# Hybrid decoder layer on eight cores: v of the first four tiles chunk by chunk in four banks, loads and casts dealt otherwise, and the last tile mixed ahead of the residual

## The diff under test

In the front, v of the four tiles goes to four banks (3, 4, 5, 6) in place of two used twice, and its products follow the chunks of the weight in steps, with the transposes of qkn and of tile 4 in between. The v casts move from ScalarE to VectorE, ScalarE squares into two buffers in turn, and tile 5 is scaled by GpSimd. ScalarE and GpSimd cast the weight of sg after the first exponentials, and GpSimd issues its two loads of the output weight there too. x of tiles 2 to 4 is loaded earlier between pieces, x of tile 6 later, behind the output weight; one staging slot is another. The qk products of tiles 0 to 2 go in chunks 0 to 5 and 6 to 7. A new function multiplies the identity with weights already there, into a bank whose content is not read: ten such products stand in the front and nine before the last output projection. In the last round VectorE normalizes and mixes tile 15 ahead of the residual of tile 14.

```diff
 LEAD = 4
-ACT_X = 6
+ACT_X = 5
 TAIL = NT - LEAD
...
 N_FRONT = len(W_FRONT)
-LATE_SLOTS = (0, 1, 2, 3, 4, 5, 6, 0, 1, 2, 3, 0)
+LATE_SLOTS = (0, 1, 2, 3, 4, 5, 6, 9, 0, 1, 2, 3)
 def piece_slot(n):
...
 def first_half_by(n):
-    return "act" if PIECES[n][:2] in ((0, C_SQ), (0, C_V), (0, C_SG)) else "dve"
+    return "act" if PIECES[n][:2] in ((0, C_SQ), (0, C_SG)) else "dve"
 def casts_done(n, engine):
...
         mT = [sb(f"mT{i}", [128, 8, 128], BF16) for i in range(2)]
+        sq_q = [sqj[:, 0:512], mT[0][:, :, :].rearrange("p c n -> p (c n)").bitcast(F32)]
+        sq_k = [sqj[:, 512:640], mT[1][:, 0:2, :].rearrange("p c n -> p (c n)").bitcast(F32)]
         gate_r, gate_s = gates[:, 0:512], gates[:, 512:1024]
...
         P_QK = [bank[0], bank[1], bank[2], bank[7]]
-        P_V = [bank[3], bank[4], bank[3], bank[4]]
+        P_V = [bank[3], bank[4], bank[5], bank[6]]
         P_SQ = [bank[5], bank[6], bank[0], bank[1]]
...
             return tile[:, :].rearrange("p (h f d) -> p h f d", h=8, f=2)
+        def n_square(f):
+            return f % 2 if f < LEAD else 0
         def wait_xn(engine, t):
...
                 sp.dma_start(out=rt[t % 4][:, :], in_=rope_d[t * 128:(t + 1) * 128, :]).then_inc(drt[t % 4], 16)
+            def load_piece(n):
+                matrix, c0, cols, first, chunks = PIECES[n]
...
+                src = (wout_d if matrix else win_d).rearrange("(c p) n -> p c n", p=128)
+                sp.dma_start(out=wslot[piece_slot(n)][:, :].rearrange("p (c n) -> p c n", c=chunks),
+                             in_=src[:, first:first + chunks, c0:c0 + cols]).then_inc(dw[piece_slot(n)], 16)
...
             load_x(1)
-            load_w(0, C_QK)
+            qk, out_ = pieces_of(0, C_QK), pieces_of(1, 0) + pieces_of(1, 512)
+            load_piece(qk[0])
             load_x(2)
+            load_piece(qk[1])
+            load_piece(qk[2])
+            load_x(3)
             load_rot(0)
-            load_x(3)
+            load_piece(qk[3])
             load_rot(1)
...
             load_w(0, C_SKV)
+            load_x(4)
             load_w(0, C_V)
-            load_x(4)
             load_w(0, C_RG)
...
             load_w(0, C_SG)
+            load_piece(out_[0])
             turn_x(LEAD + 1)
+            for n in out_[1:]:
+                load_piece(n)
             load_x(6)
-            load_w(1, 0)
             load_xr(0)
             load_rot(5)
-            load_w(1, 512)
             for t in range(NT):
...
                 ins.then_inc(done, 1)
-            def project_tiles(tiles, banks, c0, n, done):
+            def project_tiles(tiles, banks, c0, n, chunks, done):
                 for f in tiles:
                     wait_xT(pe, f)
-                for c in range(8):
+                for c in chunks:
                     last = [m for m in pieces_of(0, c0) if PIECES[m][3] <= c][-1]
...
                             ins.then_inc(done, 1)
+            def keep_busy(out, n):
+                for i in range(n):
+                    pe.matmul(out[:, :], ident[:, :], w_in_bf[:, 0, 0:512], start=True, stop=True)
             def proj_qk(f):
...
                 if t == 0:
-                    pe.wait_ge(a_vb, 3)
+                    pe.wait_ge(a_vb, 1)
                 if 0 < t <= TAIL:
...
                 if t == 0:
-                    pe.wait_ge(a_qnT, 2)
                     pe.wait_ge(a_vb, LEAD)
...
                 if t == 0:
-                    pe.wait_ge(a_qnT, 1)
+                    pe.wait_ge(a_vb, 3)
                 if 0 < t < TAIL:
...
                     pe.wait_ge(a_gs, t + 2)
-                if first and t + 1 == NT:
-                    pe.wait_ge(v_sT, 2 * NT)
                 for c in chunks:
...
             transpose_x(0)
+            wait_cast(pe, 0, 0)
+            keep_busy(P_QK[3], 1)
             transpose_x(1)
-            project_tiles([0, 1], P_QK, C_QK, 512, p_qk)
+            keep_busy(P_QK[3], 2)
+            project_tiles([0, 1], P_QK, C_QK, 512, range(0, 6), p_qk)
             transpose_x(2)
-            proj_qk(2)
+            keep_busy(P_QK[3], 2)
+            project_tiles([2], P_QK, C_QK, 512, range(0, 6), p_qk)
+            keep_busy(P_QK[3], 2)
+            project_tiles([0, 1, 2], P_QK, C_QK, 512, range(6, 8), p_qk)
             transpose_x(3)
+            keep_busy(P_QK[3], 3)
             proj_qk(3)
...
             pe.wait_ge(v_rot, 2)
-            project_tiles([0, 1, 2, 3], P_SQ, C_SQ, 512, p_sq)
+            project_tiles([0, 1, 2, 3], P_SQ, C_SQ, 512, range(8), p_sq)
             transpose_qk(2)
...
                 proj_skv(f)
-            pe.wait_ge(a_qkT, 4)
-            project_tiles([0, 1], P_V, C_V, 512, p_v)
+            pe.wait_ge(a_qkT, LEAD)
+            project_tiles([0, 1], P_V, C_V, 512, range(0, 2), p_v)
             transpose_qn(0)
+            project_tiles([0, 1], P_V, C_V, 512, range(2, 4), p_v)
             transpose_qn(1)
-            pe.wait_ge(a_vb, 2)
-            project_tiles([2, 3], P_V, C_V, 512, p_v)
+            pe.wait_ge(a_qnT, 1)
+            project_tiles([2], P_V, C_V, 512, range(0, 4), p_v)
             transpose_qn(2)
+            pe.wait_ge(a_qnT, 2)
+            project_tiles([3], P_V, C_V, 512, range(0, 4), p_v)
+            transpose_x(LEAD)
+            project_tiles([0, 1, 2, 3], P_V, C_V, 512, range(4, 6), p_v)
             transpose_qn(3)
-            transpose_x(LEAD)
+            project_tiles([0, 1, 2, 3], P_V, C_V, 512, range(6, 8), p_v)
             for t in range(TAIL):
...
                 out_part(t - 1, 1, ALL)
+            pe.wait_ge(v_sT, 2 * NT)
+            keep_busy(L_END[0], 5)
             transpose_mixed(0)
+            keep_busy(L_END[0], 4)
             transpose_mixed(1)
...
-            sq, v_, sg = pieces_of(0, C_SQ), pieces_of(0, C_V), pieces_of(0, C_SG)
+            sq, sg = pieces_of(0, C_SQ), pieces_of(0, C_SG)
             norm_stat(0)
...
             square_q(3)
-            for f in range(LEAD):
-                square_k(f)
-                copy_sv(f)
-                cast(v_[f])
-                if f > 0:
-                    qk_norm(f - 1)
-            copy_v(0)
-            copy_v(1)
+            square_k(0)
+            copy_sv(0)
+            square_k(1)
+            copy_sv(1)
+            qk_norm(0)
+            square_k(2)
+            copy_sv(2)
+            qk_norm(1)
+            square_k(3)
+            copy_sv(3)
+            qk_norm(2)
             qk_norm(3)
+            norm_stat(4)
             copy_qnT(0)
+            scale_x(4)
             copy_qnT(1)
-            norm_stat(4)
-            scale_x(4)
-            copy_v(2)
-            copy_v(3)
             copy_qnT(2)
             copy_qnT(3)
-            norm_stat(5)
-            scale_x(5)
-            for n in sg:
-                cast(n)
+            for f in range(LEAD):
+                copy_v(f)
             for t in range(NT):
...
                     copy_v(f)
+                if t == 0:
+                    norm_stat(LEAD + 1)
+                    for n in sg:
+                        cast(n)
                 if t > 0:
...
                 dve.wait_ge(a_gn, t + 1)
+                if t == 0:
+                    wait_cast(dve, sg[3], 0)
+                    wait_cast(dve, sg[3], 1)
                 if t > 0:
...
             dve.tensor_scalar(mtmp[:, 4:5], mtmp[:, 4:5], -1.0, None, ALU.mult, ALU.bypass).then_inc(v_mt, 1)
-            qk, skv, rg = pieces_of(0, C_QK), pieces_of(0, C_SKV), pieces_of(0, C_RG)
+            qk, skv, v_, rg, sg = [pieces_of(0, c0) for c0 in (C_QK, C_SKV, C_V, C_RG, C_SG)]
             copy_xT(0)
...
             cast(qk[2])
+            copy_xT(2)
             cast(qk[3])
             rotate(0)
-            copy_xT(2)
+            copy_xT(3)
             rotate(1)
+            rotate(2)
             dve.wait_ge(a_e, 2)
             dve.tensor_tensor(EBc[:, :, :], EBp[:, :, :],
                               par[:, P_MC:P_MC + 128].unsqueeze(1).to_broadcast([128, 8, 128]), ALU.mult).then_inc(v_ebc, 1)
-            copy_xT(3)
-            rotate(2)
+            rotate(3)
             dve.wait_ge(v_ebc, 1)
             dve.tensor_tensor(EBp[:, :, :], EBp[:, :, :], EBc[:, :, :], ALU.subtract).then_inc(v_ebp, 1)
-            rotate(3)
             sum_q(0)
             cast(skv[0])
             sum_q(1)
+            sum_q(2)
             cast(skv[1])
-            sum_q(2)
             sum_q(3)
             sum_k(0)
+            scale_qk(0)
+            cast(v_[0])
             sum_k(1)
-            scale_qk(0)
+            scale_qk(1)
+            cast(v_[1])
             sum_k(2)
-            scale_qk(1)
             sum_k(3)
-            cast(rg[0])
             scale_qk(2)
-            cast(rg[1])
             scale_qk(3)
+            cast(v_[2])
             copy_xT(LEAD)
-            cast(rg[2])
-            cast(rg[3])
+            cast(v_[3])
+            for n in rg:
+                cast(n)
             for t in range(NT):
...
                 denominators(t, 1)
```

(61 more changed lines are left out.)

## The computation

```
h = rms_norm(x, norm_w)                                # x: 8 x 2048 x 1024, float32
proj = einsum('bsd,de->bse', h, w_in)                  # w_in: 1024 x 2816
rq, rk, rv, rg, sq, sk, sv, sg = split(proj)           # 256 256 512 512 512 128 128 512
rq, rk = rotary(rq), rotary(rk)
ro = retention(rq, rk, rv)                             # 4 heads, chunks of 128
ro = group_norm(ro) * ret_norm_w * silu(rg)
so = sliding_window_attention(sq, sk, sv, q_norm_w, k_norm_w, sinks, rel_bias) * silu(sg)   # 8 heads, 2 kv heads, window 128
out = x + einsum('bse,ed->bsd', concat(ro, so), w_out) # w_out: 1024 x 1024
```

## Baseline

| | before |
|---|---|
| device time, median of 3 runs | 305.41 us (304.2 to 305.72) |
| profiled execution, its own time | 306.78 us |
| its span on the slowest core (core 4) | 305.2 us |
| spans of the eight cores | 299.8, 300.3, 298.4, 300.4, 305.2, 303.8, 298.8, 301.4 us |
| their mean granted TensorE clock | 0.989, 0.994, 1.000, 0.989, 0.964, 0.983, 1.000, 0.989 |

### One profiled run, no edit

How to read it: one execution, slowest core, us unless ns; L and a number is a source line. 1 busy time by engine, 2 the same in 40 slices (tenths; PEclk the granted TensorE clock), 3 DMA queues, 4 the chain that set the end, 5 groups by cost and what they waited for, 6 DMA issues and landing times.

```text
span 305.2 us, 7052 instructions; the slowest of 8 cores (298.4 to 305.2 us)
## 1 busy us (share of the span) xinstructions
PE 270.8 (89%) x1734; PEld 132.2 (43%) x1734; DVE 188.9 (62%) x573; ACT 186.3 (61%) x355; POOL 174.4 (57%) x194
## 2 busy tenths in 40 slices
PE   1676989788897999999999999999999997999975
PEld 1523445334353545454545454444535353344431
DVE  1525445426697585858585859494949496567661
ACT  3835347985837666575758485757655569377630
POOL 2126754514983939393847474747474748566930
PEclk9995798999999999999999999999999999799997
DMA  6999999979988886989897958695755545244521
GB/s 178 279 333 311 289 317 325 222 134 294 290 173 216 206 131 204 140 183 168 145 192 158 191 133 215 110 205 135 174 98 128 93 121 100 79 124 138 148 96 69
DMA packets 62983, 55.30 MB, mean 181 GB/s; under 512 B 44288, under 2 KB 46432, under 8 KB 62944
## 3 DMA queue, kind: packets, MB, share of 16 engines
q1 hardware_dynamic: 61888, 53.80, 72.9%
q0 software_dynamic: 1056, 1.05, 2.4%
HBM read 37.14 MB, written 8.39 MB: 149 GB/s over the span
## 4 chain that ended last, share of the span: by engine, by line
PE 46%; DVE 19%; issue 12%; ACT 8%; SPq 5%; DMA 4%; POOL 4%; DVEq 1%; POOLq 0%; ACTq 0%
PE p_b L471 28%; PE p_b L683 7%; DMA s_rt<-rope 4%; DVE s_ys L1061 4%; PE p_b L483 4%; POOL s_Pbf L1245 3%; SPq L360 3%; PE p_b L551 3%; DVE s_bst L1050 3%; DVE s_par L1032 2%; DVE s_ssq L993 2%; DVE s_qkn L1003 2%; DVE s_xr L1091 2%; ACT s_w_in_bf L767 1%; DVE s_w_out_bf L966 1%
## 5 line engine op out<-in xcount | busy, mean ns | idle before, releaser
L471 PE MATMUL p_b<-s_w_in_bf,s_xT 128*128 128x512 bf16 (+1 forms) x688 | 152.2, 369 | 8.8 <-DVE s_qkn L1003 4.2
L471 PEld LDWEIGHTS p_b<-s_w_in_bf,s_xT 128*128 128x128 bf16 x688 | 63.8, 100 | 72.7 <-issue 20.5
L683 PE MATMUL p_b<-s_w_out_bf,s_mT 128*128 128x512 bf16 x256 | 61.5, 394 | 0.1
L1245 POOL TENSOR_TENSOR s_Pbf<-s_Pff,s_EBc 128x512 bf16<-128x512 f32 x32 | 39.9, 1268 | 26.2 <-ACT s_Pff L866 26.2
L1254 POOL TENSOR_TENSOR s_mixed<-s_ys,s_gates 128x512 bf16<-128x512 f32 x16 | 20.3, 1267 | 49.3 <-ACT s_gates L846 44.6
L866 ACT ACTIVATE s_Pff<-p_b,s_mtmp 128x512 f32<-128x512 f32 x54 | 35.3, 684 | 11.6 <-POOL s_Pbf L1245 11.1
L683 PEld LDWEIGHTS p_b<-s_w_out_bf,s_mT 128*128 128x128 bf16 x256 | 25.3, 101 | 32.9 <-issue 6.4
L1018 DVE TENSOR_TENSOR s_sT<-p_b,s_par 128x256 bf16<-128x256 f32 x32 | 12.1, 420 | 31.4 <-PE p_b L588 31.4
L1091 DVE TENSOR_TENSOR s_xr<-p_b,s_xr 128x512 f32<-128x512 f32 x32 | 22.0, 687 | 10.7 <-PE p_b L683 10.7
L1245 POOL TENSOR_TENSOR s_Pbf<-s_Pff,s_EBp 128x512 bf16<-128x512 f32 x22 | 27.8, 1284 | 0.0
L866 ACT ACT_TABLE_LOAD x11 | 14.1, 1283 | 19.5 <-PE p_b L551 19.5
(11 more groups left out here) (107 smaller groups left out, 380.8 us busy)
## 6 DMA issues: line engine op xcount, KB each, us to landing
s_xs<-x SPq DMA_DIRECT2D x16, 512.0 KB, 5.6
s_xr<-x SPq DMA_DIRECT2D x16, 512.0 KB, 6.5
out<-s_xr SPq DMA_DIRECT2D x32, 256.0 KB, 2.7
s_st<-w_in SPq DMA_DIRECT2D x9, 512.0 KB, 12.8
s_rt<-rope SPq DMA_DIRECT2D x16, 256.0 KB, 7.1
s_xr<-w_in SPq DMA_DIRECT2D x6, 512.0 KB, 14.8
s_w_out_bf<-w_in SPq DMA_DIRECT2D x4, 512.0 KB, 11.9
s_st<-w_out SPq DMA_DIRECT2D x4, 512.0 KB, 9.0
```

What stands on the lines that cost most here:

```text
L471: ins = pe.matmul(out[:, 0:n], xT[t % NXT][:, c, :], w_in_bf[:, c, c0:c0 + n], start=c == 0, stop=c == 7)
L683: ins = pe.matmul(b_out(t)[hf][:, :], mT[t % 2][:, c, :], w_out_bf[:, c, hf * 512:(hf + 1) * 512], start=first and c == chunks[0], stop=la ...
L1245: pool.tensor_tensor(Pbf[2 * g + which][:, :], p_buffer(t, which, g), EB[:, g * 4:(g + 1) * 4, :].rearrange("p h i -> p (h i)"), ALU.mult) ...
```

## Forecast, written ahead of the run

Loads and a serial hand-over between engines bound the kernel until the loop's first round, then a nearly full TensorE. Gains of 1.5 (start, net) + 1 (end) + 1 (clock) = 3.5 us gave 302.0 us, range 298.0 to 306.0.

## Measured

Change in run time: +6.2%.

| | before | after |
|---|---|---|
| device time, median of four | 305.27 us (304.2 to 305.72) | 324.78 us (323.67 to 336.62) |
| ratio to before, 95% interval | | 1.0619 [1.0566, 1.0671] |
| spans of the eight cores | 298.4 to 305.2 us | 319.2 to 322.7 us |
| their granted TensorE clock | 0.964 to 1.000 | 0.947 to 0.968 |

The account below looks back on a forecast made before the run.

Parts of the forecast that it names:

- The step that said the loop starts 3 us earlier: Before the main loop: four v banks and four fewer ScalarE casts start its first qk projection some 3 us earlier.
- The step that gave back 1.5 us for tile 6: Round 0: x of tile 6 waits behind three output weights, 5 to 7 us of queue; 1.5 of 3 us remain.
- The end: Last output projection: residual of 0.69 us leaves the chain, unread products fill the gap and keep the clock; 1 us gain.
- The clock from 10 to 50 us: Front, given in the prediction as 20 to 50 us: a steadier TensorE clock may give 1 us more.
- The way to slower that was named: Late tile 6 stalls round 0 by 5 us and ten front products sit on TensorE's path: 308 us; slower 0.17.

## Looking back

### Why the prediction was wrong

The forecast was 302.0 us (298.0 to 306.0), faster; measured were 324.78.

**Main cause.** The change pushes loads out of a stretch in which they ran and into one that was already full. From 55 to 75 us the kernel before moved 4.3 MB and the changed one 1.4 MB (65 to 70 us: a DMA share of 0.00); the rest came in one crowd from 72 us on, at shares of 0.94 to 1.07 from 75 to 90 us, and from 75 to 95 us both kernels moved the same 4.9 MB, so nothing was made up. Whatever load came last in the crowd held an engine that runs in order: x of tile 6 held ScalarE for 13.05 us, and through it TensorE for 12.74. Three moves did it: tile 5 is normalised behind the first exponentials, so its transposing DMA held SyncE's queue until 71.32 us (64.12 before); x of tile 6 stands behind the output weight; and GpSimd's two loads of the output weight went from 53 to 74 us and took 21.0 us to land, not 10.1.

With all three back at their old times, and two orders of the front mended so that GpSimd's loads could go early (the last two v casts and the first two copies of qkn moved forward), the rest of the change gave 306.21 us, a ratio of 1.0024 [0.9998, 1.0051] to the kernel before. Two of the moves were put into the kernel before one at a time: x of tile 6 behind the output weight made it 314.68 us, GpSimd's late loads 313.35 us. The third was not run there; tile 5 put back alone in the changed kernel took it to 314.44 us. The costs don't add, since they are one crowd: in the changed kernel x of tile 6 issued first left 316.95 us, and tile 5 and the load order both put back left 313.68, and the wait only went from tile 6 to the rope of tile 5 (9.10 us) or to a transpose (6.29 us).

SyncE's queue stood twice. Ahead of tile 5 it waited from 45.6 to 61.28 us, since the first piece of the output weight needed a staging slot that VectorE frees with a gate cast at 60.67, now behind the v casts. The kernel before had issued one load between 44.8 and 64.12 us too, so it is the second wait, for tile 5, that sets the two 7.2 us apart.

The Trainium skill, "DMA: Bandwidth & Descriptors", section "Anatomy of one DMA — SWDGE (gpsimd) path", says that DMA engines never wait on semaphores; the sequencer that issues does, ahead of the dispatch. The trace agrees for SyncE's queue: SyncE issued one load between 45.6 and 71.3 us, and the engines' share fell to 0.00. The Trainium skill, same page, section "Issuing engines are not separate DMA queues", says that what GpSimd issues shares the same 16 engines with the rest. The trace agrees: among SyncE's loads GpSimd's two took 21.0 us to land, not 10.1.

**The step that said the loop starts 3 us earlier: wrong in sign.** The prediction took 3 us from four banks for v and from four casts less on ScalarE. The first qk projection of the loop starts at 63.7 us, not 58.4 (medians of the cores). The wait for the banks had been only 0.87 us of TensorE's time, and the new orders on the engines cost more. The v casts now stand between VectorE's steps for qkn, and TensorE waited 0.55 and 1.17 us for the first two; it waited 2.70 us for the first copy of qkn, which stands behind the norm of tile 4 on ScalarE; and with these waits its clock fell (0.50 to 0.73 from 55 to 60 us, 1.00 before). I priced the four casts that ScalarE loses and not their place in VectorE's order: the last ran at 60.28 us, where ScalarE's ran at 51.44. That one did not hold TensorE, but GpSimd's loads wait for it: with tile 5, the load order and these loads put back, the loads still went only at 62.64 us and the time was 311.16. With tile 5 and the load order put back, mending both orders (the copies and the casts) brought the start 3.1 us forward and the time down by 3.2 us, to 310.45; what each of the two is worth was not run.

**The step that gave back 1.5 us for tile 6: right mechanism, mis-sized.** It took three more transfers as 5 to 7 us of queue and left 1.5 us of loss net. Its place behind the output weight, alone in the kernel before, made it land 12.8 us after its issue, not 4.3, so the queue was 8.5 us, not far off; but the whole of it was lost, 9.4 us, where the sum charged 1.5. In the changed kernel it was also issued 9.25 us later, and ScalarE stood 13.05 us. That delay was readable in the diff: tile 5's norm moves behind the first exponentials, and the transpose that needs it stands ahead of tile 6 in the queue. For the size the rows were there too: the DMA share was 0.99 from 70 to 80 us, so a late load found no room.

**What the prediction did not look at:** the bytes of the other loads that move with the head of the queue, and GpSimd's two loads.

**The end: about right.** Tile 15 mixed ahead of the residual and the nine unread products, put alone into the kernel before, gave 304.09 us, 0.9974 [0.9947, 1.0001]: about 1 us, where 1 was forecast, not clear of nothing. The 5.30 us projection stood on one core; the other seven ran theirs in 3.61 us already.

**The clock from 10 to 50 us, put at 1 us: no gain seen.** It was 0.83 to 1.00 by core before and 0.96 on seven of the eight cores after: steadier, not higher everywhere. What the unread products cost by themselves was not run.

**The way to slower that was named,** a stall at tile 6, was the right one of the three moves; 5 us was put on it, and 308 us on the whole.

### What to carry to other kernels

Before moving work across engines, mark each load that waits for it, and each that stands behind that one in the same queue, and write down when each is issued before and after; then compare bytes by stretch. Where the share of the DMA engines is near 1 in the next stretch, bytes held back are paid for at the rate of that stretch, by whatever in-order engine needs the last of them. If undoing one suspect moves the wait to another tile, look for the common resource instead of the next tile.

### What the runs showed of the hardware

- A load of 512 KB landed 12.8 to 13.6 us after its issue in all three runs that put it behind the output weight, although their issues lay over 8 us apart (issued at 66.40, 66.48 and 74.82 us). Issued ahead of the output weight at 65.57 us, the same load took 4.3 us.
- The issue of a transposing DMA held SyncE's queue for 8.26 to 10.77 us in the crowd (8.26 and 9.42 with GpSimd's loads late in the kernel before; 10.18 with tile 5 and the load order put back, 10.77 with the front mended too), and for 1.3 us with room (at 71.32 us).
- TensorE stood at its lower clock level (1.2 GHz) after the idle of 12.74 us, with a granted clock of 0.50 from 85 to 95 us: eight products took 3.59 us, where the same eight take 1.89 in the steady loop.
